# Six edits at the seams of a two-layer transformer kernel: input by tiles, one weight chunk in halves, first key columns behind the last expert, norm statistics by bank, output in halves

## The chip, the cores and the metric

The kernel runs on one core of one Trainium2 chip. The metric is the device time in microseconds (us) of one execution, as a median over several. A core has five engines with queues of their own: TensorE (PE, matrix products, its weight loads shown apart as PEld), VectorE (DVE), ScalarE (ACT), GpSimd (POOL) and SyncE (SP). They meet only through semaphores. SP and POOL issue the DMAs here, and the same 16 DMA engines move the bytes of both. PE's accumulators are eight PSUM banks of 128 x 512 floats.

## The reference, cut to what matters

Two decoder layers on x of 256 tokens by 1024, all in float32:

```python
def reference(x, ...):
    for i in range(2):
        x = layer_norm(ALPHA * x + mixer_i(x), ln1_g, ln1_b)
        x = layer_norm(ALPHA * x + moe_ffn(x, ...), ln2_g, ln2_b)
    return x

# mixer_0: x @ w_in (1024 x 1720) feeds sparse attention (8 heads) and latent attention (8 heads), then w_out
# mixer_1: q, k, v = split(x @ w_qkv (1024 x 3072)); rope on q and k; 16 heads of causal attention; then w_out
# moe_ffn: sigmoid router, 64 experts (1024 -> 256 -> 1024, SwiGLU), top 8 of each token, and one shared expert
# layer_norm: (x - mean) * rsqrt(var + 1e-5) * g + b over the 1024 columns
```

## The kernel before, in words

The 256 tokens stand as NT = 2 tiles of 128 rows. Each engine's program is written out by hand, in the order in which it runs. There is no scheduler: what an engine does next is the next instruction of its own program, once its semaphore waits are met.

**Weights of the mixers.** They come in 18 numbered chunks of up to 2 MB, through a ring `mring` of MR = 3 slots; chunk n lies in slot n % 3. POOL issues them in order of number (`columns`, L507), and before each it waits, in `next_chunk` (L498), until the product that used the slot last (list `LAST_USE`) is done. Chunks 0 to 3 are the columns of `w_in`. Chunks 9 to 14 are `w_qkv` in pieces of 512 columns, in the order q, k, v of heads 0 to 7 and q, k, v of heads 8 to 15. Chunks 15 and 16 are `w_out`, 17 the router. Chunk 9 alone is issued by SP (L486), right behind the last expert's weights of layer 0. Chunks 10 and 11 wait in POOL for `experts_done` (L540), since slots 1 and 2 hold parts of the expert stage until then: copies of the tokens (`xh`, `xl`), gathered tokens (`xg`, two buffers of eight tiles) and `yl`. `CHUNKS` says by how much a chunk raises its slot's semaphore.

**Start.** SP loads `ident` (64 KB, the head of `table`), x (1 MB, one DMA), and, after chunk 0 has landed, the masks and the rest of `table` (517 KB, with the rotary tables). PE turns x by transposes (`transposed`, L589; one record in the trace each), ACT copies tile 0 and DVE tile 1 into `xT`, and PE then makes `product(0, "proj", c)` (L610) for chunks c = 0 to 3. One product of one tile and 512 columns is 8 `matmul` calls; each shows as two records of 128x512, so 16 in all. Products go to PSUM banks 1 and 0 in turn (`work_items`): tile 0 of chunk 0 to bank 1, tile 1 to bank 0, tile 0 of chunk 1 to bank 1 again. A bank comes free when its result was taken. The result of chunk 0 is taken by the rope on DVE (L1463 to L1466), which waits for the table (L1569).

**Expert stage.** It runs in pairs of experts in a hardware loop, 32 pairs a layer. SP loads gate, up and down weights (1 MB each) into a ring of slots as PE releases them. At the end PE scatters the last pair into four banks that hold the layer's sum, bank 4 + 2t + n for token tile t and column half n: first n = 0 for both tiles, then, after DVE's split of that half (L1844), n = 1 (L1082). It then signals `window_done` once (L1195).

**Norm behind the experts.** DVE waits for `window_done` (L1908), signals `experts_done`, and runs `norm_tile` (L1532) for tile 0 and then tile 1: two `bn_stats` (L1538), `bn_aggr`, var, ACT's square root (L1259), two multiplications of half a tile (L1549), reciprocal, and one last operation over the tile (L1553) that signals `x_ready`. In layer 0 the result is layer 1's x; in layer 1 SP stores it, one DMA for each tile (L490).

**Layer 1's projections.** PE's order is: transposes of tile 0, product of chunk 9 (q) for tile 0, transposes of tile 1, chunk 10 (k) for tile 0, then tile 1 of both, then chunk 11 (v) for tile 0:

```python
                    transposed(1, "xT", 0)
                    turned("xT", 0)
                    product(1, "proj", 0, xT, 9, 512, [0])
                    transposed(1, "xT", 1)
                    product(1, "proj", 1, xT, 10, 512, [0])
                    turned("xT", 1)
                    product(1, "proj", 0, xT, 9, 512, [1])
                    product(1, "proj", 1, xT, 10, 512, [1])
```

ACT copies the transposes of tile 0 (and, in layer 1, of tile 1), and in its program these copies stand behind the square roots of both tiles.

## Time and profile before

| | before |
|---|---|
| median of 3 runs | 1327.64 us (1326.90 to 1329.48) |
| the profiled execution, its own time | 1329.82 us |
| its span, first to last instruction | 1328.0 us |
| mean granted clock of TensorE | 0.988 |
| PE busy | 1230.2 us, 93% |
| DVE busy | 387.6 us, 29% |
| ACT busy | 286.2 us, 22% |
| HBM read, mean over the span | 447.34 MB, 338 GB/s |
| chain that ended last | PE 61%, DMA 30%, DVE 3% |

All times of rows are us from the start of the span, unless a duration is marked ns. An "xN" is a number of instructions merged into a row. A bracket at a row's end is the engine's idle time just before it and what ended that. Matmul ends are modelled, so neighbouring rows of PE can overlap by some 0.1 us.

### The profile page before, as it was taken

Reading aid. Unit: us, or ns where it says so; the run is one execution under the profiler, and the core shown is the slowest. Engines: PE = TensorE matmul, PEld = TensorE weight load, DVE = VectorE, ACT = ScalarE, POOL = GpSimd, SP = SyncE. Lnnn points to the kernel's source line nnn. Section 1 sums busy time; section 2 is a strip of 40 time slices with the busy share of each in tenths; the row PEclk is TensorE's granted clock in tenths of the full one; section 3 lists DMA queues with packets and bytes.
Section 4 is the critical chain, followed back from the end, with each engine's and each line's share of the span. In section 5 each row is a group of like instructions: output and inputs, shape, how many; then the busy total and the mean of one; then the engine's idle time right before and its main releaser. Section 6 shows DMA issues by size and latency. Waiting matters only on the chain.

```text
span 1328.0 us, 17165 instructions
## 1 busy us (share of the span) xinstructions
PE 1230.2 (93%) x6506; PEld 562.8 (42%) x6506; DVE 387.6 (29%) x858; ACT 286.2 (22%) x716; POOL 29.7 (2%) x39
## 2 busy tenths in 40 slices
PE   7977999999999999898979999999999999998985
PEld 3565583434433333333334556534434333333332
DVE  1566471221221122211132535522112212221114
ACT  0244321221221122111110332222112211211111
POOL 1100000000000000000001000000000000000000
PEclk9998999999999999999989999999999999999998
DMA  9830187999999999999984316689999999999995
GB/s 333 270 127 10 40 341 285 390 417 417 417 416 417 419 418 418 416 417 415 406 343 154 136 69 250 244 352 415 417 417 416 417 418 418 418 417 416 417 412 199
DMA packets 86222, 449.31 MB, mean 338 GB/s; under 512 B 7280, under 2 KB 7408, under 8 KB 54928
## 3 DMA queue, kind: packets, MB, share of 16 engines
q1 hardware_dynamic: 77280, 414.04, 76.7%
q0 software_dynamic: 8880, 34.38, 7.5%
q8 instruction: 47, 0.77, 0.2%
q14 instruction: 15, 0.12, 0.0%
HBM read 447.34 MB, written 1.05 MB: 338 GB/s over the span
## 4 chain that ended last, share of the span: by engine, by line
PE 61%; DMA 30%; DVE 3%; SPq 3%; issue 2%; ACT 1%; DVEq 0%; POOLq 0%
DMA ring<-in_l_exp_up_dram 28%; PE bank L1060 24%; PE bank L616 9%; PE bank L1071 7%; PE bank L935 4%; PE bank L1017 3%; PE bank L1093 2%; PE bank L955 2%; SPq L369 1%; DMA mring<-in_l_w_qkv_dram 1%; PE bank L640 1%; PE bank L666 1%; SPq L434 1%; PE bank L1169 1%; PE bank L627 1%
## 5 line engine op out<-in xcount | busy, mean ns | idle before, releaser
L1060 PE MATMUL bank<-ring,xg 128*64 128x512 f32 x2016 | 452.7, 594 | 39.4 <-DMA ring<-in_l_exp_up_dram 39.4
L1060 PEld LDWEIGHTS bank<-ring,xg 128*64 128x64 f32 x2016 | 151.5, 137 | 334.0 <-issue 298.9
L1071 PE MATMUL bank<-ring,pt_sb 128*64 128x512 f32 x1008 | 233.8, 598 | 7.3 <-ACT pt_sb L1384 7.3
L1830 DVE SCALAR_TENSOR_TENSOR mix<-bank,gate_of,mix 128x256 f32<-128x256 f32 x64 | 31.0, 484 | 443.0 <-ACT mix L1377 443.0
L616 PE MATMUL bank<-mring,xT 128*128 128x512 f32 (+1 forms) x320 | 135.9, 582 | 6.5 <-DMA mring<-in_l_w_qkv_dram 3.1
L1844 DVE TENSOR_TENSOR yl<-bank,yh 128x512 fp32r<-128x512 f32 x128 | 88.5, 692 | 159.1 <-ACT yh L1390 159.1
L1377 ACT ACTIVATE mix<-bank 128x256 f32<-128x256 f32 x64 | 24.6, 384 | 463.2 <-PE bank L1060 463.2
L1071 PEld LDWEIGHTS bank<-ring,pt_sb 128*64 128x64 f32 x1008 | 68.7, 136 | 129.5 <-issue 120.1
L1390 ACT ACTIVATE yh<-bank 128x512 fp32r<-128x512 f32 x128 | 76.4, 597 | 184.8 <-PE bank L1071 184.8
L616 PEld LDWEIGHTS bank<-mring,xT 128*128 128x128 f32 x320 | 60.7, 196 | 73.9 <-issue 69.0
L1838 DVE COPY xg<-bank 128x512 f32<-128x512 f32 x64 | 43.9, 691 | 125.1 <-PE bank L1017 125.1
L1017 PE MATMUL bank<-sel,xh 128*128 128x256 f32 x256 | 77.2, 326 | 2.3 <-DVE sel L1817 0.9
L1017 PE MATMUL bank<-sel,xl 128*128 128x256 f32 x256 | 65.4, 280 | 0.0
L1093 PE MATMUL bank<-yh,selT 32*128 32x512 f32 x496 | 62.9, 496 | 0.0
L935 PE MATMUL bank<-mring,mix 128*128 128x512 f32 x128 | 57.2, 595 | 2.2 <-ACT mix L1255 2.2
L1017 PEld LDWEIGHTS bank<-sel,xh 128*128 128x128 f32 x256 | 48.2, 188 | 25.0 <-issue 22.8
L1373 ACT ACTIVATE xg<-bank 128x512 f32<-128x512 f32 x64 | 38.2, 597 | 71.6 <-PE bank L1017 71.6
L1093 PE MATMUL bank<-yl,selT 32*128 32x512 f32 x496 | 49.5, 388 | 0.0
L1017 PEld LDWEIGHTS bank<-sel,xl 128*128 128x128 f32 x256 | 48.5, 190 | 0.5 <-issue 0.5
L1093 PEld LDWEIGHTS bank<-yh,selT 32*128 32x128 f32 x496 | 23.7, 181 | 58.8 <-issue 51.6
L1384 ACT ACTIVATE pt_sb<-bank 128x256 f32<-128x256 f32 x64 | 24.5, 383 | 50.1 <-PE bank L1033 48.0
L935 PEld LDWEIGHTS bank<-mring,mix 128*128 128x128 f32 x128 | 23.4, 190 | 27.8 <-issue 25.2
(224 smaller groups left out, 867.0 us busy)
## 6 DMA issues: line engine op xcount, KB each, us to landing
ring<-in_l_exp_down_dram SPq DMA_DIRECT2D x126, 1024.0 KB, 18.5
ring<-in_l_exp_gate_dram SPq DMA_DIRECT2D x118, 1024.0 KB, 15.0
ring<-in_l_exp_up_dram SPq DMA_DIRECT2D x118, 1024.0 KB, 17.3
mring<-in_l_w_qkv_dram POOLq DMA_DIRECT2D x5, 2048.0 KB, 8.9
mring<-in_l_w_out_dram POOLq DMA_DIRECT2D x4, 2048.0 KB, 8.4
ring<-in_l_exp_gate_dram SPq DMA_DIRECT2D x16, 512.0 KB, 14.4
ring<-in_l_exp_up_dram SPq DMA_DIRECT2D x16, 512.0 KB, 15.8
mring<-in_l_w_in_dram POOLq DMA_DIRECT2D x3, 2048.0 KB, 15.5
```

The costliest lines, as they stand in the source:

```text
L616: ins = mm(w[:, 0:width], src[:, k, t * P:(t + 1) * P], m[:, k, :], start=(k == 0), stop=(k == KD - 1))
L935: ins = mm(w[:, :], mixT[:, k, t * P:(t + 1) * P], m[:, k, :], start=(k == 0), stop=(k == KD - 1))
L955: ins = mm(s_bank[b][:, j * T + t * P:j * T + (t + 1) * P], mat[:, k, j * P:(j + 1) * P], xT[:, k, t * P:(t + 1) * P], start=(k == 0), sto ...
L1017: ins = mm(cols[:, t], part[t][:, k, :], sel[buf][:, t, :], start=(part is xh), stop=(part is xl))
L1060: ins = mm(bank[1][b * CAP:(b + 1) * CAP, :], xg[buf][k][:, c:c + CAP], wgu(s)[:, :, k, :], start=(k == 0), stop=(k == KD - 1))
L1071: ins = mm(s_bank[n][b * CAP:(b + 1) * CAP, :], comb[:, buf, j * P + b * CAP:j * P + (b + 1) * CAP], wd(s)[:, j, n * 512:(n + 1) * 512], s ...
L1093: ins = mm(bank[4 + 2 * t + n][:, :], selT[seats, buf, t * P:(t + 1) * P], part[seats, n * 512:(n + 1) * 512], start=False, stop=False, sk ...
L1373: act.activation(xg[buf][k][:, :], src[:, :], cp).then_inc(S["xg_even"], 1)
L1390: act.activation(yh[:, n * 512:(n + 1) * 512], s_bank[n][:, :], cp).then_inc(S["y_part"], 1)
L1830: stt(h_sb, bank[1][:, FF:2 * FF], gate_of[:, j:j + 1], sil, ALU.mult, ALU.mult).then_inc(S["h_ready"], 1)
L1838: dve.tensor_copy(xg[buf][k][:, :], src[:, :]).then_inc(S["xg_odd"], 1)
L1844: tt(yl[:, c], s_bank[n][:, :], yh[:, c].bitcast(F32), ALU.subtract).then_inc(S["y_split"], 1)
```

## The change

The diff, cut: the declarations of semaphores are left out, and so are four further places where a chunk's number 11 to 14 is replaced by `QKV_CHUNK[n]`.

```diff
-LAST_USE += [(1, "proj", c, 1) for c in range(6)] + [(1, "out", 0, 1), (1, "out", 1, 1), (1, "router", 1)]
+LAST_USE += [(1, "proj", c, 1) for c in (0, 2, 1, 3, 5, 4)] + [(1, "out", 0, 1), (1, "out", 1, 1), (1, "router", 1)]
...
+CHUNKS = [16] * 4 + [32, 96, 16, 16, 32] + [0, 16, 0] + [16] * 5 + [32]
+QKV_CHUNK = (9, 11, 10, 12, 14, 13)
...
-        xg_at = [[home["xT"] + 2 * D * i for i in range(4)] + [slot1 + 4 * D + 2 * D * i for i in range(4)],
-                 [home["x"] + 2 * D * i for i in range(4)] + [slot2, slot2 + 2 * D, home["xg6"], home["kfull"] + 3 * D]]
+        xg_at = [[home["xT"] + 2 * D * i for i in range(4)] + [slot2, slot2 + 2 * D, home["xg6"], home["kfull"] + 3 * D],
+                 [home["x"] + 2 * D * i for i in range(4)] + [slot1 + 4 * D + 2 * D * i for i in range(4)]]
...
         @block.sync
-            sp.dma_start(x[:, :, :], A["x"][0].rearrange("(t p) d -> p t d", p=P)).then_inc(x_in, 16)
+            for t in range(NT):
+                sp.dma_start(x[:, t, :], A["x"][0, t * P:(t + 1) * P, :]).then_inc(x_in[t], 16)
...
                     sp.wait_ge(experts_done, 1)
+                    sp.wait_ge(chunk_in[10 % MR], CHUNK_VALUE[10])
                 load_gate_up(0, A[pre + "sh_gate"], A[pre + "sh_up"])
...
-                    sp.dma_start(mring[:, 0, :].rearrange("p (k n) -> p k n", k=KD),
-                                 A[p_names[1] + "w_qkv"][:, 0:512].rearrange("(p k) n -> p k n", k=KD)).then_inc(first_qkv_in, 16)
+                    for at, landed in ((0, first_q_in), (D, first_k_in)):
+                        sp.dma_start(mring[:, 2 * at // D, :].rearrange("p (k n) -> p k n", k=KD),
+                                     A[p_names[1] + "w_qkv"][:, at:at + 512].rearrange("(p k) n -> p k n", k=KD)).then_inc(landed, 16)
             for t in range(NT):
-                sp.wait_ge(x_ready, 3 * NT + t + 1)
-                sp.dma_start(out[0, t * P:(t + 1) * P, :], x[:, t, :]).then_inc(out_done, 16)
+                for n in range(2):
+                    c = slice(n * 512, (n + 1) * 512)
+                    sp.wait_ge(out_ready, 2 * t + n + 1)
+                    sp.dma_start(out[0, t * P:(t + 1) * P, c], x[:, t, c]).then_inc(out_done, 16)
...
         @block.gpsimd
-                    for a, w in IN_CHUNKS:
+                    s = next_chunk()
+                    for half, landed in enumerate((first_half_in, chunk_in[s])):
+                        ks = slice(4 * half, 4 * half + 4)
+                        pool.dma_start(mring[:, s, :].rearrange("p (k n) -> p k n", k=KD)[:, ks],
+                                       A[pre + "w_in"][:, 0:512].rearrange("(p k) n -> p k n", k=KD)[:, ks]).then_inc(landed, 16)
+                    for a, w in IN_CHUNKS[1:]:
                         columns(A[pre + "w_in"], a, w)
...
-                    for n in range(1, 6):
-                        columns(A[pre + "w_qkv"], (n % 3) * D + (n // 3) * 512, 512)
+                    for n in (2, 1, 3, 5, 4):
+                        if n == 1:
+                            next_chunk()
+                        else:
+                            columns(A[pre + "w_qkv"], (n % 3) * D + (n // 3) * 512, 512)
...
         @block.tensor
+            def product_of_halves(l, chunk):
+                m = mring[:, chunk % MR, :].rearrange("p (k n) -> p k n", k=KD)
+                w = open_work((l, "proj", 0, 0))
+                for kh in range(2):
+                    if l == 0 and kh == 0:
+                        pe.wait_ge(first_half_in, 16)
+                    else:
+                        chunk_landed(pe, chunk)
+                    copied((l, "xT", 0, kh))
+                    for k in range(4 * kh, 4 * kh + 4):
+                        ins = mm(w[:, :], xT[:, k, 0:P], m[:, k, :], start=(k == 0), stop=(k == KD - 1))
+                close_work(ins, (l, "proj", 0, 0))
+            def keep_clock(n):
+                for _ in range(n):
+                    mm(bank[0][:, :], identb[:, :], maskb[:, :], start=True, stop=True)
...
-            pe.wait_ge(x_in, 16)
             pe.wait_ge(ident_in, 16)
+            for i in range(8):
+                pe.transpose(bank[0][:, i % 4 * P:(i % 4 + 1) * P], ident, ident)
...
-                    for t in range(NT):
-                        turned("xT", t)
-                        product(0, "proj", 0, xT, 0, 512, [t])
+                    product_of_halves(0, 0)
+                    turned("xT", 1)
+                    product(0, "proj", 0, xT, 0, 512, [1])
...
+                    keep_clock(12)
                     transposed(1, "xT", 0)
-                    turned("xT", 0)
-                    product(1, "proj", 0, xT, 9, 512, [0])
+                    product_of_halves(1, QKV_CHUNK[0])
                     transposed(1, "xT", 1)
-                    product(1, "proj", 1, xT, 10, 512, [0])
+                    product(1, "proj", 1, xT, QKV_CHUNK[1], 512, [0])
...
                                 ins = mm(bank[4 + 2 * t + n][:, :], selT[:, buf, t * P:(t + 1) * P],
                                          part[:, n * 512:(n + 1) * 512], start=False, stop=False, skip_group_check=True)
-                    return ins
+                            ins.then_inc(S["window_done"], 1)
...
         @block.vector
-                stt(x[:, t, :], x[:, t, :], rstd[:, 0:1], lnp[:, 1, :], ALU.mult, ALU.add).then_inc(x_ready, 1)
+                if not last:
+                    stt(x[:, t, :], x[:, t, :], rstd[:, 0:1], lnp[:, 1, :], ALU.mult, ALU.add).then_inc(x_ready, 1)
+                else:
+                    for n in range(2):
+                        c = slice(n * 512, (n + 1) * 512)
+                        stt(x[:, t, c], x[:, t, c], rstd[:, 0:1], lnp[:, 1, c], ALU.mult, ALU.add).then_inc(out_ready, 1)
...
-                    dve.wait_ge(S["window_done"], w + 1)
+                    for n in range(2):
+                        for t in range(NT):
+                            dve.wait_ge(S["window_done"], w * 4 + (2 * n + t + 1))
+                            ins = dve.bn_stats(stat[:, t, 6 * n:6 * n + 6], bank[4 + 2 * t + n][:, :])
+                    ins.then_inc(S["stats_taken"], 1)
+                    dve.wait_ge(S["stats_taken"], w + 1)
                 dve.engine_nop().then_inc(experts_done, 1)
                 for t in range(NT):
-                    norm_tile(t, lambda n, t=t: bank[4 + 2 * t + n][:, :])
+                    norm_tile(t, lambda n, t=t: bank[4 + 2 * t + n][:, :], stats=False, last=(l == 1))
```

Chunk 10 is now v of heads 0 to 7 and chunk 11 k; chunk 13 is v of heads 8 to 15 and chunk 14 k. Line numbers of the changed kernel lie 9 to 53 above those of before.

PE's program at the layer seam, before: the end of the expert loop (L1186), transposes (L598), the products of `w_qkv` (L616).

```order
1035 L1186 REGISTER_ALU
1036 L1186 COMPARE_AND_BRANCH
1037 L598 MATMUL bank<-cst,x 128x128 x8
1038 L616 MATMUL bank<-mring,xT 128x512 x8
1039 L598 MATMUL bank<-cst,x 128x128 x8
1040 L616 MATMUL bank<-mring,xT 128x512 x32
```

The same place in the changed kernel: L657 is `keep_clock`, L651 `product_of_halves`, L618 the transposes, L636 the other products.

```order
1037 L1226 REGISTER_ALU
1038 L1226 COMPARE_AND_BRANCH
1039 L657 MATMUL bank<-maskb,identb 128x512 x12
1040 L618 MATMUL bank<-cst,x 128x128 x8
1041 L651 MATMUL bank<-mring,xT 128x512 x8
1042 L618 MATMUL bank<-cst,x 128x128 x8
1043 L636 MATMUL bank<-mring,xT 128x512 x32
```

Twelve products of bf16 constants stand between the expert loop and the transposes. The products themselves keep their places.

DVE's program behind the last expert of layer 1, before: the two splits (L1844), the loop's end (L1888, L1909), then the norm of both tiles.

```order
807 L1844 TENSOR_TENSOR yl<-bank,yh 128x512
808 L1888 REGISTER_ALU
809 L1888 COMPARE_AND_BRANCH
810 L1909 ISA
811 L1538 BN_STATS stat<-bank 128x6 x2
812 L1540 BN_AGGR mv<-stat 128x2
813 L1543 TENSOR_SCALAR var<-mv 128x1
814 L1549 SCALAR_TENSOR_TENSOR x<-bank,mv,lnp 128x512 x2
815 L1552 RECIPROCAL rstd<-std 128x1
816 L1553 SCALAR_TENSOR_TENSOR x<-x,rstd,lnp 128x1024
817 L1538 BN_STATS stat<-bank 128x6 x2
818 L1540 BN_AGGR mv<-stat 128x2
```

The same place in the changed kernel (L1891 is the split, L1958 the statistics, L1582 the aggregation).

```order
813 L1891 TENSOR_TENSOR yl<-bank,yh 128x512
814 L1957 ISA
815 L1958 BN_STATS stat<-bank 128x6
816 L1957 REGISTER_ALU
817 L1958 BN_STATS stat<-bank 128x6
818 L1957 REGISTER_ALU
819 L1958 BN_STATS stat<-bank 128x6
820 L1957 REGISTER_ALU
821 L1958 BN_STATS stat<-bank 128x6
822 L1935 REGISTER_ALU
823 L1935 COMPARE_AND_BRANCH
824 L1961 ISA
```

All four statistics now stand ahead of the loop's end and of the signal `experts_done` (the last ISA row); the two of tile 1 no longer stand between the two tiles' norms.

POOL's queue in layer 1, before, with the semaphores it waits for (`work_full` is raised by a finished product).

```order
25 L509 DMA mring<-in_l_w_qkv_dram 128x8x512 [waits work_full1,experts_done,work_full0]
26 L509 DMA mring<-in_l_w_qkv_dram 128x8x512 [waits work_full1]
27 L509 DMA mring<-in_l_w_qkv_dram 128x8x512 [waits work_full0]
28 L509 DMA mring<-in_l_w_qkv_dram 128x8x512 [waits work_full1] x2
29 L517 DMA lnp<-in_l_ln_g_dram 128x1024 [waits ln_used]
```

The same queue in the changed kernel.

```order
26 L522 DMA mring<-in_l_w_qkv_dram 128x8x512 [waits work_full1,experts_done,work_full0]
27 L522 DMA mring<-in_l_w_qkv_dram 128x8x512 [waits work_full0,work_full1]
28 L522 DMA mring<-in_l_w_qkv_dram 128x8x512 [waits work_full1] x2
29 L530 DMA lnp<-in_l_ln_g_dram 128x1024 [waits ln_used]
```

One load of `w_qkv` has left the queue (SP issues it). The load of chunk 13 waits for the last product of v, where it waited for that of k, and chunk 14 stands behind it.

## Rows read from the trace of the kernel before

**Rows 1.** Chain of waits, expert stage of layer 0: start, us, what.
```profile
571.58 0.34 SPq L369
...
573.02 21.27 DMA ring<-in_l_exp_up_dram
...
594.43 7.10 PE bank L1060 x32
```

**Rows 2.** Chain of waits at the start.
```profile
1.26 10.55 DMA mring<-in_l_w_in_dram
11.95 29.40 PE bank L616 x64
```

**Rows 3.** Timeline at the start: start, us, engine, line, operation, [idle before <-releaser].
```profile
6.44 3.42 PE L598 MATMUL bank<-cst,x 128*128 128x128 f32 x16 [6.44 <-DMA x<-in_x_dram]
...
22.60 0.18 DVE L1570 TENSOR_SCALAR seats<-cst 128x32 f32<-128x32 f32 x1 [11.78 <-DMA cst<-in_table_dram]
...
24.07 0.69 DVE L1466 TENSOR_TENSOR ring<-tmp 128x512 f32<-128x512 f32 x1
...
27.73 0.69 DVE L1463 TENSOR_TENSOR tmp<-bank,cst 128x512 f32<-128x512 f32 x1 [2.97 <-PE bank L616]
```

**Rows 4.** Stretches: width, busy us of PE, PEld, DVE, ACT, POOL, clock, DMA share, GB/s.
```profile
0.00:6.00 6.00, 0.00 (x0) 0.00 (x0) 0.00 (x0) 1.28 (x1) 3.02 (x7) 1.00 0.65 200
6.00:8.00 2.00, 1.56 (x8) 1.56 (x8) 0.00 (x0) 0.41 (x1) 0.00 (x0) 1.00 1.03 420
```

**Rows 5.** Timeline of PE, ACT and DVE at the layer seam.
```profile
672.56 1.97 PE L598 MATMUL bank<-cst,x 128*128 128x128 f32 x8 [4.86 <-DVE x L1553]
675.45 8.55 PE L616 MATMUL bank<-mring,xT 128*128 128x512 f32 x16 [0.92 <-ACT xT L1214]
683.84 1.05 PE L598 MATMUL bank<-cst,x 128*128 128x128 f32 x8
...
674.18 0.20 ACT L1259 ACTIVATE std<-var 128x1 f32<-128x1 f32 x1 [4.27 <-DVE var L1543]
...
665.76 0.69 DVE L1844 TENSOR_TENSOR yl<-bank,yh 128x512 fp32r<-128x512 f32 x1 [1.03 <-ACT yh L1390]
667.94 1.29 DVE L1538 BATCH_NORM_STATS2 stat<-bank 128x6 f32<-128x512 f32 x2 [1.49 <-PE bank L1082]
```

**Rows 6.** Chain of waits behind the layer seam.
```profile
668.49 19.47 DMA mring<-in_l_w_qkv_dram
...
688.01 29.43 PE bank L616 x64
...
718.31 6.87 PE bank L616 x16
```

**Rows 7.** Timeline of SP behind the last expert of layer 0.
```profile
645.36 0.67 SPq L486 DMA_DIRECT2D mring<-in_l_w_qkv_dram  x1
```

**Rows 8.** DMA issues from 640 to 655, 665 to 673 and 758 to 763: KB each, median us from issue to landing.
```profile
mring<-in_l_w_qkv_dram SPq DMA_DIRECT2D x1, 2048.0 KB, 23.3
...
mring<-in_l_w_qkv_dram POOLq DMA_DIRECT2D x2, 2048.0 KB, 23.8
...
mring<-in_l_w_out_dram POOLq DMA_DIRECT2D x1, 2048.0 KB, 8.5
```

**Rows 9.** Timeline of PE across two idle stretches of layer 0's mixer.
```profile
81.98 2.82 PE L775 MATMUL bank<-mring,mix 128*128 128x384 f32 x8 [2.70 <-ACT mix L1214]
...
103.91 4.52 PE L784 MATMUL bank<-mring,mix 128*128 128x512 f32 x6 [2.59 <-DVE ring L1673]
```

**Rows 10.** Timeline of POOL and PE where w_out is loaded and used, layer 1.
```profile
779.86 0.56 POOL L547 DMA_DIRECT2D mring<-in_l_router_dram  x1 [17.81 <-PE bank L616]
...
787.51 3.60 PE L935 MATMUL bank<-mring,mix 128*128 128x512 f32 x8
```

**Rows 11.** Timeline of DVE at the end.
```profile
1323.68 1.28 DVE L1553 SCALAR_TENSOR_TENSOR x<-x,rstd,lnp 128x1024 f32<-128x1024 f32 x1
```

**Rows 12.** DMA issues, whole kernel: the stores.
```profile
out_dram<-x SPq DMA_DIRECT2D x2, 512.0 KB, 2.6
```

55 lines of the change are left out of this document (31 added, 24 removed).

## The prediction

> **What bounds the kernel now.** I read the page's slices first: PE is busy in nearly every slice, and the DMA engines run flat out through the expert stages, which are most of the span. So the question is whether time won ahead of an expert stage survives it. The chain of waits says yes: SP's issue follows a release by PE, the landing of those weights follows the issue, PE's next pair follows the landing [rows 1]. The stream is started by PE's own progress, so a PE that arrives some us earlier ends the stage earlier by as much. That leaves the three seams the edits touch, each read in the timeline.
>
> At the start PE waits for x until 6.44 and for chunk 0 of `w_in` until 11.95, then runs 64 records in 29.40 us [rows 2, 3]. Sixteen warm records take 6.87 us, 0.43 each [rows 6]; 64 should take 27.5, so 1.9 us are a stretch at the lower clock (1.2 instead of 2.4 GHz).
>
> At the layer seam PE idles 4.86 us while DVE norms tile 0, comes back at half clock (transposes 1.97 us where the second set takes 1.05, the q product 8.55 instead of 6.87), and then waits until 688.01 for k [rows 5, 6]: POOL issued k only after the experts were done, among eight megabytes of other loads, and it took 19.47 us [rows 6]. The 64 records behind that wait again take 29.43 instead of 27.5 [rows 6]: 1.9 us of cold clock.
>
> At the end the two norms run one behind the other on DVE, and the last store follows.
>
> **The start.** Chunk 0 now lands in halves. By 6.0 us the DMAs have moved 6.0 x 200 GB/s = 1.2 MB [rows 4]. Ident and x are 1.11 MB, so the first half (1.05 MB) is complete after 2.16 MB: 0.96 MB more at 420 GB/s [rows 4], at 8.3. The same count puts the end of the whole chunk (3.21 MB) at about 11.0, and PE saw it at 11.95 [rows 2], so I add 0.8 and have the first half at 9.1. By then PE is through with the transposes of x (16 records, 3.42 us, of which the second tile starts when x is whole, at 6.44 [rows 3]). The eight transposes of ident ahead of them run while x is still on its way, and cost nothing; without that cover they would cost their own 8 x 0.21 = 1.7 us. PE starts its products 2.85 us earlier. Before, both tiles of chunk 0 were done at about 27.5, as DVE's rope of tile 1 started at 27.73 [rows 3]; now at 24.7 with the cold stretch, at 22.8 without it.
>
> Here a new wait comes in. The product of chunk 1, tile 0, goes to the bank of chunk 0, tile 0, which DVE's rope frees. That rope waits for the table, which lands at 22.60, and ends at 24.07 + 0.69 = 24.76 [rows 3]. The table is issued after the whole of chunk 0, which lands no earlier than before. So PE goes on at 24.85 in either case. Queued behind it is all of layer 0's mixer. Gain 27.5 - 24.85 = 2.6 us. Bounds: 0 (the first half lands with the second) and 2.8 (the table a little earlier).
>
> **The layer seam, statistics.** Four statistics on DVE, at half of 1.29 each [rows 5], start when the second split is done, 665.76 + 0.69 = 666.45, and end at 669.05 at the earliest. Before, tile 0's pair ended at 667.94 + 1.29 = 669.23 [rows 5]. The new loop end and its semaphore stand between, so tile 0 is ready when it was, at 672.5, plus or minus 0.2. Tile 1 gains its pair, 1.29 us. That matters to ACT: its copies of tile 0's transposes stand behind tile 1's square root, which ran at 674.18 [rows 5] and will run at about 672.9. `experts_done` comes some 1.2 us later, and with it POOL's next load and SP's shared weights, which now wait for v as well; nothing needs either within 30 us.
>
> **The layer seam, k.** SP issues q at 645.36, and it lands 23.3 later, at 668.7 [rows 7, 8]. K stands behind it in the same queue, 2.1 MB at about 420 GB/s [rows 4], so it lands near 673.7, or 676 if v on POOL's queue takes a share. It moves into a lull: the last expert's weights are in by then. Slot 2 must be free of gathered tokens at that time; for this the two `xg` buffers swap half their tiles, which moves no instruction and costs nothing.
>
> Then PE: transposes from 672.6; ACT's first copy is over 0.6 us behind the first four of them, and the product of halves starts at 674.0 warm (before: 675.45 [rows 5]), takes 6.87 [rows 6], then 0.9 for the second transposes: k starts at 681.8, if the clock stays at 2.4 GHz. The twelve filler products end near 670.3, so PE idles 2.3 us. Two idle stretches of that size went both ways: after 2.70 us eight records of 384 columns took 0.35 each (warm), after 2.59 us six of 512 took 0.75 each, where warm ones take 0.43 [rows 9]. The Trainium skill ("TensorE: Matmul & The Clock Gate", Part 1) says the clock is throttled by default, that activity releases it, and that the monitor runs free of the kernel, so the cold part differs from run to run. By that rule the two outcomes are about equally likely; by the rows, one of two.
>
> I take the drop, since a second short gap (the wait for ACT's copy) follows: it costs what the stretches above cost, 1.6 us, and k starts at 683.4. Gain 688.01 - 683.4 = 4.6, and the 1.9 of the cold stretch behind the wait that goes: 6.5. Bounds: 4.1 (cold as before, and once more behind) and 8.1 (warm).
>
> **Behind it, POOL's order.** The second half of `w_out` takes the slot of v of heads 8 to 15, and so follows the last projection, which POOL saw end at 779.86 [rows 10]; before, it was issued 18 us sooner. At 8.5 us from issue to landing [rows 8] it is there at 788.35; PE used it from 787.51 [rows 10]. A new wait of 0.7 us (bounds 0 and 2), on the path. The second k load stands behind the second v load, and lands some 3 us before its use.
>
> Layer seam: 6.5 - 0.7 = 5.8 us.
>
> **The end.** Tile 1's pair of statistics leaves the chain, 1.29 us [rows 5]. The last operation, 1.28 us [rows 11], is cut in two for each tile: +0.1 each, so 0.2, and 0.1 for the new semaphore. The last store is 256 KB instead of 512, which took 2.6 [rows 12]: at 420 GB/s [rows 4] half of it saves at most 0.6, at least 0; I take 0.4. Gain 1.4 us (bounds 0.9 and 1.7). The Trainium skill ("DMA: Bandwidth & Descriptors", Anatomy of one DMA) speaks against cutting: about 2 us fixed for each DMA beside its bytes; by it the two sizes would take 3.2 and 2.6, a saving of 0.6, since the fixed parts of two stores overlap. By it the gain at the end is 1.6.
>
> **Sum.** 2.6 + 5.8 + 1.4 = 9.8 us. The profiled execution took 1329.82 for a span of 1328.0, 2.2 us above the median; it would take 1320.0. Against the median, 1327.64 - 9.8 = 1317.8.
>
> **Rivals.**
>
> Warm through the seam: the fillers hold the clock. For it: the 2.70 us stretch [rows 9]. Against: the 2.59 us one. 1.6 us more: 1316.2.
>
> The start pays nothing: SP's x and POOL's first half share the engines so that the halves land together. For it: both are in flight at once from 2 us on. Against: by 6.0 us the bytes moved are hardly more than x, so x goes first and the chunk in order behind it [rows 4]. 1320.4.
>
> The gain at k is taken back in the seam: k, sharing with v and the ln parameters, lands as late as k did before. Then only the start, the end and little else is left, less the wait for `w_out`: 2.6 + 1.4 - 0.7 = 3.3, 1324.3; with no gain at the start, no change. For it: k took 19.47 [rows 6]. Against: that was with six megabytes of SP's loads beside it, which now wait for v.
>
> Slower: `w_out`'s second half is late in earnest. POOL's loads at the seam took 23.8 us in the middle of two [rows 8]. If this one did, PE would wait 15.3 us longer than I have it: 1317.8 + 15.3 = 1333.1. It decides from a landing 12.5 us later than 8.5. For it: it is the one load now issued within 8 us of its use. Against: 8.5 us was measured for its like in the same stretch, when SP has nothing in flight.
>
> **How the numbers follow.** Forecast 0.44 (own range 1316.8 to 1319.2), warm 0.29, start without gain 0.13, k late 0.08, `w_out` late 0.03, and 0.03 for something I don't see. The cold stretches of the mixers may fall otherwise, 1.6 us apiece. Range 1313.5 to 1322.0: the low end is all upper bounds less a wait (2.8 + 8.1 + 1.7 = 12.6) and one cold stretch fewer, the high end the start without gain and one more. A measurement of this kernel can't tell less than 0.2% (2.7 us) from none. Faster by more: 0.92. Within: half of the late k, 0.04. Slower: 0.04.
>
> **What would show it.** At the start PE's first 128x512 record near 9.1, and a wait of PE on DVE's rope just before 24.85. At the seam no wait of PE on `w_qkv`, k's product from 681.8 (warm) or 683.4, tile 0 ready when it was relative to the last scatter, then a wait on `w_out` under 2 us. At the end no statistics between the two tiles. I am wrong if PE waits for k or v, if the expert stages get longer, or if the first half lands near 11.8.

## The result: 1.7 us faster instead of 9.8

The changed kernel takes 1325.84 us (median of 20 runs, 1322.43 to 1328.15); the kernel before, in the same runs, takes 1327.51 (20 runs, 1325.2 to 1331.76). The ratio is 0.9984, with an interval of 0.9976 to 0.9992: 1.1 to 3.2 us faster. The forecast was 9.8 us, with 1313.5 as the low and 1322.0 as the high end.

The profiled executions are 1329.82 us (span 1328.0) before and 1325.49 us (span 1323.7) after, 4.3 us apart. The table cuts both spans at the same instructions (of TensorE, and POOL's split of x ahead of the experts) and so says where these 4.3 us come from.

| stretch (us) | before | after | gain |
|---|---|---|---|
| start to the first transposes behind chunk 1's products | 41.19 | 38.68 | 2.5 |
| rest of layer 0's mixer | 142.42 | 142.88 | -0.5 |
| router and experts of layer 0 to the last scatter | 484.09 | 484.35 | -0.3 |
| last scatter to the first transposes behind k | 49.57 | 47.57 | 2.0 |
| from there to the first product with `w_out` | 63.76 | 63.76 | 0.0 |
| rest of layer 1's mixer, with the wait for `w_out` | 50.41 | 51.81 | -1.4 |
| router and experts of layer 1 to the last scatter | 484.25 | 484.18 | 0.1 |
| last scatter to the end | 12.31 | 10.47 | 1.8 |

Start, expert stages and end do what the sum said. The layer seam does not: 2.0 us instead of 6.5. The chain of waits of the changed kernel over that seam (start, us, what):

```profile
664.71 1.19 PE bank L1122 x4
665.90 5.76 issue
671.67 4.25 PE bank L657 x11
675.91 0.89 issue
676.80 0.62 PE bank L618 x4
677.44 0.61 ACT xT L1254
678.05 0.14 issue
678.18 7.11 PE bank L651 x16
685.29 0.89 PE bank L618 x8
686.17 27.47 PE bank L636 x64
```

The last scatter ends at 665.90. L657 is the loop of the twelve fillers, meant to run right behind it. They start 5.76 us later, put down to "issue": no semaphore holds them. They take 4.25 us at half clock, then comes a second, shorter issue gap, and the transposes of tile 0 (L618) start at 676.80. DVE had that tile ready long before (timeline of DVE):

```profile
664.57 2.48 DVE L1958 BATCH_NORM_STATS2 stat<-bank 128x6 f32<-128x512 f32 x4
...
669.24 1.28 DVE L1596 SCALAR_TENSOR_TENSOR x<-x,rstd,lnp 128x1024 f32<-128x1024 f32 x1
670.44 0.20 DVE L1582 BATCH_NORM_AGGREGATE mv<-stat 128x2 f32<-128x12 f32 x1
```

Tile 0 is done at 670.52, 4.6 us behind the scatter. In the kernel before it was done 4.8 us behind it and the transposes followed at once [rows 5]; here they come 6.3 us after it. The wait for k is gone, and with it the cold stretch behind it (27.47 instead of 29.43 [rows 6]).

The granted clock by stretches (width; busy of PE, PEld, DVE, ACT, POOL; clock, DMA share, GB/s):

```profile
666.00:668.00 2.00, 0.00 (x0) 0.00 (x0) 1.73 (x5) 0.20 (x1) 0.16 (x1) 1.00 1.05 388
668.00:670.00 2.00, 0.00 (x0) 0.00 (x0) 1.93 (x4) 0.00 (x0) 0.76 (x1) 0.57 0.75 256
...
672.00:674.00 2.00, 2.00 (x6) 0.76 (x5) 1.59 (x3) 0.00 (x0) 0.00 (x0) 0.50 1.03 395
674.00:676.00 2.00, 1.91 (x7) 0.71 (x5) 0.00 (x0) 0.00 (x0) 0.00 (x0) 0.72 0.83 311
```

The clock falls to its lower level (1.2 GHz) in the gap, before a single filler has run, and comes back while they run. So the product is warm, 7.11 us, but it stands behind transposes that come 6.3 us late.

What happens in the gap stands in the DMA view. One row of it (queue: packets, MB, share of 16 engines), of the changed kernel from 668.3 to 669.3:

```profile
q8 instruction: 1, 0.02, 6.5%
```

And of the kernel before, from 667.4 to 668.4:

```profile
q8 instruction: 1, 0.02, 5.7%
```

A packet of 16 KB on the instruction queue. I read it as program text on its way to TensorE: outside the loops some 180 to 330 matmul and weight-load records of TensorE lie between two such packets, and `e5_block` below moves the stall by moving that text. In the kernel before it starts 0.2 us ahead of the last scatter's end, while the DMA engines are nearly idle (39 GB/s from 667.5 to 668.5). In the changed kernel the loads of q and k fill them (388 GB/s in the row from 666 to 668), and it starts 2.5 us behind the scatter. A second packet follows 5.9 us behind the first, from 674.3 to 675.4, and the second gap ends 1.4 us behind it.

The start and the end, from the timeline:

```profile
9.12 7.31 PE L651 MATMUL bank<-mring,xT 128*128 128x512 f32 x16 [0.18 <-DMA mring<-in_l_w_in_dram]
16.27 7.03 PE L636 MATMUL bank<-mring,xT 128*128 128x512 f32 x16
24.87 13.97 PE L636 MATMUL bank<-mring,xT 128*128 128x512 f32 x32 [1.58 <-DVE ring L1506]
...
1311.89 2.48 DVE L1958 BATCH_NORM_STATS2 stat<-bank 128x6 f32<-128x512 f32 x4
...
1319.83 1.41 DVE L1600 SCALAR_TENSOR_TENSOR x<-x,rstd,lnp 128x512 f32<-128x512 f32 x2
```

The first half of chunk 0 is there at 9.1, and PE waits for the rope until 24.87, as forecast. At the end the statistics stand ahead of both tiles, and DVE's last operation ends at 1321.24, 2.5 us before the span's end.

### The profile page after: what moved, and what is told of

Same layout as the page of the kernel before. It is cut to its first block, busy times and chain, and to the rows that moved or that the text cites. A ratio compares the mean times of both kernels' runs of the same rounds, so it can differ in the third digit from the quotient of the medians.

```text
span 1323.7 us, 17220 instructions
## 1 busy us (share of the span) xinstructions
PE 1231.9 (93%) x6525; PEld 562.6 (43%) x6526; DVE 387.1 (29%) x860; ACT 286.3 (22%) x716; POOL 29.5 (2%) x39
## 4 chain that ended last, share of the span: by engine, by line
PE 61%; DMA 30%; SPq 3%; DVE 3%; issue 2%; ACT 1%; DVEq 0%; POOL 0%; POOLq 0%
DMA ring<-in_l_exp_up_dram 28%; PE bank L1100 24%; PE bank L636 8%; PE bank L1111 8%; PE bank L975 4%; PE bank L1057 3%; PE bank L1133 3%; PE bank L995 2%; SPq L378 2%; SPq L444 1%; PE bank L1209 1%; PE bank L705 1%; PE bank L679 1%; PE bank L666 1%; DMA cst<-in_table_dram 1%
## 5 line engine op out<-in xcount | busy, mean ns | idle before, releaser
L1891 DVE TENSOR_TENSOR yl<-bank,yh 128x512 fp32r<-128x512 f32 x128 | 88.5, 691 | 159.4 <-ACT yh L1430 159.4
L636 PE MATMUL bank<-mring,xT 128*128 128x512 f32 (+1 forms) x288 | 117.1, 562 | 1.9 <-DVE ring L1506 1.6
L636 PEld LDWEIGHTS bank<-mring,xT 128*128 128x128 f32 x288 | 52.9, 190 | 59.2 <-issue 58.9
## 6 DMA issues: line engine op xcount, KB each, us to landing
ring<-in_l_exp_up_dram SPq DMA_DIRECT2D x16, 512.0 KB, 15.7
```

The lines of the kernel that those rows point to most:

```text
L636: ins = mm(w[:, 0:width], src[:, k, t * P:(t + 1) * P], m[:, k, :], start=(k == 0), stop=(k == KD - 1))
L1891: tt(yl[:, c], s_bank[n][:, :], yh[:, c].bitcast(F32), ALU.subtract).then_inc(S["y_split"], 1)
```

## The experiments

Each kernel was timed against the kernel before on the same chip; of that, the medians were 1327.1, 1326.9 and 1327.4 in the three groups of runs. "Behind the scatter" always counts from the end of layer 0's last scatter in that kernel's own trace. Three theories stood for the 5.76 us, named T1 to T3 in the first expectations: T1, the program text behind the loop has to be fetched; T2, leaving the loop costs a fixed time; T3, the fillers wait for the bank they write. The diffs are cut; "..." stands for what is left out.

**No fillers** (`e1_no_fill`)

```diff
-                    keep_clock(12)
                     transposed(1, "xT", 0)
```

> The changed kernel without its twelve filler products ahead of layer 1's transposes. In the trace of the changed kernel PE is idle for 5.8 us behind the last scatter, starts the fillers at 671.67, 1.1 us after tile 0 was ready, runs them at half clock until 676.8, and only then turns tile 0. Theory T1 (PE's code behind the expert loop is not there yet when the loop ends: it is fetched by DMA, behind the loads of q and k) and theory T2 (leaving the loop costs PE a fixed 5.5 us or so): the first transpose now starts some 5.8 us behind the last scatter, where the first filler started, and the time falls by 5.1 us less 1 to 2 us for cold transposes and products: 3 to 4 us under the changed kernel. Theory T3 (the fillers alone wait, for bank 0): the first transpose starts as soon as tile 0 is ready, 4.6 us behind the last scatter, and the time falls by 4 to 6 us. A rival for the whole, T4 (the fillers cost nothing in most executions and the gain went elsewhere): no change within 0.1%.

Measured: 1321.59 us, ratio 0.9963 (0.9949 to 0.9978). PE's timeline:

```profile
670.99 1.94 PE L618 MATMUL bank<-cst,x 128*128 128x128 f32 x8 [5.53 <-DVE x L1595]
672.86 8.92 PE L651 MATMUL bank<-mring,xT 128*128 128x512 f32 x16
681.62 1.05 PE L618 MATMUL bank<-cst,x 128*128 128x128 f32 x8
682.51 1.88 PE L636 MATMUL bank<-mring,xT 128*128 128x512 f32 x4
```

The transposes start 5.5 us behind the scatter, near the 5.8 of T1 and T2 and not at the 4.6 of T3. k starts 17.05 us behind the scatter instead of 20.1, although transposes and product are partly cold. The twelve fillers cost 3 us there. Between the medians lie 4.2 us, but these come from different groups of runs; between the ratios, 0.9963 and 0.9984, lie 2.8. T4, no change, falls.

**The fillers inside the loop** (`e2_fill_in_loop`)

```diff
-                    keep_clock(12)
...
                     scatter(w * PAIRS + (PAIRS - 1), 1)
+                    if l == 0:
+                        keep_clock(12)
```

> The changed kernel with its twelve fillers moved into the body of layer 0's expert loop, right behind the last scatter. T1 and T2: they start with no gap behind the scatter, take 2.6 us at full clock, and the transposes start some 5.8 us behind the scatter (if the code is fetched while they run) or 8.4 us (if only behind them); in the first case with a shorter idle stretch than without fillers, so that the products run warm: 0 to 1.6 us better than without fillers, 3 to 5 us under the changed kernel. T3: the fillers still start late, by 5 us, and nothing is won.

Measured: 1326.54 us, ratio 1.0001 (0.9988 to 1.0014). PE's timeline:

```profile
665.64 2.54 PE L657 MATMUL bank<-maskb,identb 128*128 128x512 bf16 x11
676.45 1.86 PE L618 MATMUL bank<-cst,x 128*128 128x128 f32 x8 [8.27 <-issue]
678.23 9.14 PE L651 MATMUL bank<-mring,xT 128*128 128x512 f32 x16
```

The fillers, whose text is there already, run without a gap and at full clock, so T3 falls. But the transposes come 10.9 us behind the scatter, where the changed kernel has them, and cold, so the expected gain of 3 to 5 us is not there. The second text packet lies at 674.1 to 675.2 here, and the gap ends 1.3 us behind it. That gap was not in T1 as it stood: it speaks for a second block that had to come.

**The kernel before, with fillers** (`e4_before_fill`)

```diff
+                    keep_clock(12)
                     transposed(1, "xT", 0)
                     turned("xT", 0)
```

> The kernel before, with the twelve fillers ahead of layer 1's transposes and nothing else. There SP loads q alone behind the last expert, and the DMA engines stand half idle from 664 to 670. T1: the fillers start earlier than in the changed kernel, 2 to 4 us behind the last scatter, since the fetch has no k load beside it; they are through about when tile 0 is ready, and as k lands at 688 anyway, the time is that of before within 0.1%. T2: they start 5.8 us behind the last scatter as in the changed kernel, delay the first transpose by some 4 us; k hides most of this, 0 to 2 us slower. T3: as T2.

Measured: 1327.6 us, ratio 1.0004 (0.999 to 1.0018). PE's timeline:

```profile
671.92 2.54 PE L623 MATMUL bank<-maskb,identb 128*128 128x512 bf16 x11 [2.99 <-issue]
674.30 1.05 PE L598 MATMUL bank<-cst,x 128*128 128x128 f32 x8
677.99 7.13 PE L616 MATMUL bank<-mring,xT 128*128 128x512 f32 x16 [2.65 <-issue]
```

With idle DMA engines behind the scatter the gap is 2.99 us instead of 5.76: T2 falls. That the gap depends on what the DMA engines move is settled by `e7_q_alone` below. The second gap stands between the transposes and the product here, 1.5 us behind the second packet (675.5 to 676.5). The clock stayed up, and still nothing was gained, as k came from its load at 689.48.

**Chunks 13 and 14 exchanged** (`e3_k2_first`)

```diff
...
-QKV_CHUNK = (9, 11, 10, 12, 14, 13)
+QKV_CHUNK = (9, 11, 10, 12, 13, 14)
...
-                    for n in (2, 1, 3, 5, 4):
+                    for n in (2, 1, 3, 4, 5):
```

> The changed kernel with chunks 13 and 14 exchanged: k of heads 8 to 15 takes v's old slot 1, v of heads 8 to 15 slot 2, so that the second half of w_out again follows the product of k and not the last product. If the wait of 1.1 us that the changed kernel's trace shows on w_out is on the path: 1.1 us less (0.08%) and no wait of PE on w_out in the trace. If that time is taken back behind it (PE waits for ACT or DVE instead): no change, and a new wait of about 1 us within the next 15 us.

Measured: 1324.51 us, ratio 0.9983 (0.997 to 0.9997). That is 1.3 us under the changed kernel's median, but the two ratios to the kernel before, 0.9983 and 0.9984, do not tell them apart. The traces do. The changed kernel has this wait in PE's timeline:

```profile
785.03 3.70 PE L975 MATMUL bank<-mring,mix 128*128 128x512 f32 x8 [1.14 <-DMA mring<-in_l_w_out_dram]
```

Here it is gone, and the stretch with it is 50.40 us, as before, instead of 51.81. The wait that the change brought in at `w_out`, 1.1 us in the timeline and 1.4 in the stretch, came from the order of chunks 13 and 14 alone.

**Where a block of text ends** (`e5_block`)

```diff
-                    keep_clock(12)
...
                     scatter(w * PAIRS + (PAIRS - 1), 1)
+                    if l == 0:
+                        keep_clock(12)
                     with pe.If(w + 1 < windows):
                         start(w + 1)
                         first_octs(w + 1)
+                        if l == 0:
+                            keep_clock(32)
```

> The changed kernel with layer 0's twelve fillers moved into the loop body behind the last scatter (as in e2_fill_in_loop), and 32 more fillers in the branch behind them that the last window skips, so that they are never executed here: they only push the program text behind the loop 64 instructions or more further on. Theory A (TensorE's text comes in 16 KB blocks; what follows the loop stalls where a block ends, and in the changed kernel and in e2_fill_in_loop a block ends at the transposes of x tile 0): the block that comes about 3.1 us behind the last scatter now holds the transposes, the products and more, so the fillers run straight behind the scatter at full clock (2.5 us), the transposes start within 0.6 us of 671.0 (with the first block, or when tile 0 is ready at about 670.1) and not at 676.5, the product of halves starts near 672.3 at full clock (7.1 us), k near 680.5 instead of 688.1; time 1318.7 us (1317.5 to 1320.0), against 1326.5 of e2_fill_in_loop. Rival B (the second gap has nothing to do with where a block ends, and belongs to the loop's end or to the loads that run then): the transposes start at 676.5 again, and the time is 1326.5. Rival C (the end of the block falls in the few instructions between the branch and the transposes): a gap of 8 us stays as well, but with no instruction of TensorE in it; 1326.5.

(The 3.1 us of that text were read 0.6 us too late; by the DMA view it is 2.5, in this kernel too.)

Measured: 1323.12 us, ratio 0.9971 (0.9956 to 0.9986). PE's timeline:

```profile
667.43 2.76 PE L657 MATMUL bank<-maskb,identb 128*128 128x512 bf16 x12
673.09 1.13 PE L618 MATMUL bank<-cst,x 128*128 128x128 f32 x8 [2.89 <-DVE x L1599]
674.55 8.58 PE L651 MATMUL bank<-mring,xT 128*128 128x512 f32 x16 [0.33 <-ACT xT L1257]
```

The scatter ends at 667.60 in this trace. Instructions that are never executed moved the transposes from 10.9 to 5.5 us behind it: theory A holds, and B and C fall. The transposes still start 0.9 us after tile 0 is ready (672.21): the first text packet ends at 671.2. What missed is the clock, 0.53 from 674 to 676 though the fillers had run until 670.2: the product took 8.58 us, k started 16.3 us behind the scatter, and the time is 4.4 us over the expected 1318.7. Against `e2_fill_in_loop`, from which that number was worked out, 1.5 us of this are the cold product (8.58 us instead of 7.1); the rest lies outside the seam: in this trace layer 0's mixer is 1.1 us longer, its expert stage 1.1, and the stretch with the wait for `w_out` 0.5.

**The same, with the exchange and the table first** (`e6_block_k2_table`)

```diff
...
+            sp.dma_start(cst[:, P:N_CONST], table[:, P:N_CONST]).then_inc(table_in, 16)
             sp.dma_start(scratch[:, 0:N_MASK], masks).then_inc(masks_in, 16)
             sp.dma_start(pe_sb[:, :], peT).then_inc(masks_in, 16)
-            sp.dma_start(cst[:, P:N_CONST], table[:, P:N_CONST]).then_inc(table_in, 16)
...
```

> e5_block with two more edits: chunks 13 and 14 of layer 1 exchanged as in e3_k2_first (there 1.3 us, as TensorE no longer waits for w_out), and the rest of the constant table loaded ahead of the masks and the transposed positions on SP's queue, so that the rotation of the queries, for which TensorE waits 1.58 us at 24.87 in the changed kernel, can start earlier. Theory A and additive parts: 1318.7 - 1.3 - 1.2 = 1316.2 us (1315.0 to 1318.0). If the 1.58 us wait is set by VectorE's own work ahead of the rotation and not by the table: 1317.4. If the block theory falls: 1324.

Measured: 1319.32 us, ratio 0.9939 (0.9923 to 0.9954); 3.8 us under `e5_block`, where 2.5 were expected of the two edits. The time itself is over the expected 1315.0 to 1318.0, in part because the seam is cold here too (the product takes 8.38 us). The wait for the rope is gone from PE's timeline:

```profile
9.11 7.95 PE L651 MATMUL bank<-mring,xT 128*128 128x512 f32 x16 [0.18 <-DMA mring<-in_l_w_in_dram]
16.90 20.76 PE L636 MATMUL bank<-mring,xT 128*128 128x512 f32 x48
37.50 1.04 PE L747 MATMUL bank<-cst,ring 128*128 128x128 f32 x8
```

The first transposes behind chunk 1 come at 37.50 instead of 38.68, 1.2 us as expected.

**q alone behind the last expert** (`e7_q_alone`): no fillers, k by POOL after the experts, the order of before.

```diff
...
-                    for at, landed in ((0, first_q_in), (D, first_k_in)):
+                    for at, landed in ((0, first_q_in),):
...
-                    for n in (2, 1, 3, 5, 4):
...
+                    for n in range(1, 6):
...
```

> The changed kernel without fillers, with only the query columns of layer 1's first weights loaded behind the last expert, as before the change; the key columns come by POOL after the experts, in the old order. Theory A (the first block of text waits behind the transfers that fill the DMA engines): they are idle when the last scatter ends, so the block comes within 0.6 us of it, TensorE waits for tile 0 alone and its transposes start within 0.5 us of it (about 4.7 us behind the last scatter, against 5.53 in e1_no_fill), the product of halves about 6 behind it; but k waits for its load until about 22 us behind the scatter, as in the kernel before. So the early load of the key columns is worth what e1_no_fill has over this kernel: about 5.0 us; time 1326.6 us (1325.5 to 1327.8). Rival (the early load hardly matters, since k is held by something else): 1321.6 to 1323.

Measured: 1320.22 us, ratio 0.9954 (0.9937 to 0.9971). PE's timeline:

```profile
671.12 1.97 PE L615 MATMUL bank<-cst,x 128*128 128x128 f32 x8 [4.66 <-DVE x L1592]
673.01 9.18 PE L648 MATMUL bank<-mring,xT 128*128 128x512 f32 x16
...
682.91 27.63 PE L633 MATMUL bank<-mring,xT 128*128 128x512 f32 x64
```

And a row of its DMA view from 666.8 to 667.8 (35 GB/s in all):

```profile
q8 instruction: 1, 0.02, 5.5%
```

One half held: with the engines idle the text comes 0.4 us behind the scatter, and the transposes start within 0.1 us of tile 0 (671.08). TensorE's program has as many records here as in `e1_no_fill`, where the text came 2.5 us behind the scatter; between the two the loads differ. The other half fell, by 6.4 us of time: k does not wait. Its load, issued by POOL at 668.4, takes 9.4 us instead of 19.47 [rows 6]. What differs for k from the kernel before is a line of the change that the sum did not price: SP now holds the shared experts' weights, and the expert weights behind them, until these columns are in. The next two kernels take that apart.

**Only the hold** (`e10_hold_only`): the kernel before with this one line.

```diff
                     sp.wait_ge(experts_done, 1)
+                    sp.wait_ge(chunk_in[10 % MR], 80)
                 load_gate_up(0, A[pre + "sh_gate"], A[pre + "sh_up"])
```

> The kernel before with one wait more: SP issues layer 1's shared expert loads (and the expert loads behind them) only when the first key columns have landed. Theory D (what held k before was not that its load starts late, but that 6 MB of SP's loads share the DMA engines with it): the load of the key columns takes about 9.5 us instead of 19.5, k starts 17.1 us behind the last scatter instead of 20.3, behind the product of the queries and the transposes of tile 1 and no load; time 1327.0 - 3.2 = 1323.8 us (1322.8 to 1325.0). Rival (the early load was what counted, and e7_q_alone gained elsewhere): 1326 to 1327.5; or, slower, if the shared experts' weights, now some 9 us later, come too late: 1328 and more, with a wait for them behind the router.

Measured: 1325.48 us, ratio 0.9982 (0.9968 to 0.9996). PE's timeline:

```profile
669.62 1.97 PE L599 MATMUL bank<-cst,x 128*128 128x128 f32 x8 [4.85 <-DVE x L1554]
672.51 8.59 PE L617 MATMUL bank<-mring,xT 128*128 128x512 f32 x16 [0.92 <-ACT xT L1215]
680.94 1.05 PE L599 MATMUL bank<-cst,x 128*128 128x128 f32 x8
681.83 27.63 PE L617 MATMUL bank<-mring,xT 128*128 128x512 f32 x64
```

The loads of these columns among the DMA issues between 640 and 700 (KB each, median us from issue to landing):

```profile
mring<-in_l_w_qkv_dram POOLq DMA_DIRECT2D x3, 2048.0 KB, 9.5
```

k starts 17.06 us behind the scatter instead of 20.3, and takes 27.63 us instead of 29.43: theory D holds to 0.1 us in the trace. The medians give 1.9 us (0.5 to 4.2 by the ratio), within which the expected 3.2 lie, though the time is 0.5 us over the expected range.

**Only the early load** (`e11_no_hold`): `e1_no_fill` without the hold.

```diff
                     sp.wait_ge(experts_done, 1)
-                    sp.wait_ge(chunk_in[10 % MR], CHUNK_VALUE[10])
```

> e1_no_fill (the changed kernel without fillers) without SP's wait for the key and value columns ahead of the shared experts' loads: the key columns still come early, behind the last expert. Theory D: early load and held-back loads do the same thing, either is enough for k; k starts 17 us behind the scatter as in e1_no_fill, and only the value columns land later (about 20 us behind their issue instead of 9.1), which k's 27.6 us cover; the wait for w_out stays near 0.8 us. Time 1321.6 us (1320.6 to 1322.8). Rival (the loads that now fill the DMA engines delay the program text of TensorE or the value columns): slower by 1 to 4 us, with a wait of TensorE for the value columns near 710.

Measured: 1322.63 us, ratio 0.9966 (0.9953 to 0.998). k starts 17.17 us behind the scatter. So of the two, hold and early load, either is enough and both add nothing: 20.3 us with neither, 17.06, 17.17, and 17.05 with both. A small part of the rival was there: the second text packet, among full DMA engines, stops the product once, in PE's timeline:

```profile
672.82 3.32 PE L650 MATMUL bank<-mring,xT 128*128 128x512 f32 x4
676.43 5.42 PE L650 MATMUL bank<-mring,xT 128*128 128x512 f32 x12 [0.29 <-issue]
```

**The start alone** (`e8_start_only`) and **the end alone** (`e12_end_only`), each put into the kernel before.

```diff
...
+            for t in range(NT):
+                sp.dma_start(x[:, t, :], A["x"][0, t * P:(t + 1) * P, :]).then_inc(x_in[t], 16)
...
+                    product_of_halves(0, 0)
...
```

> The kernel before with the start of the change alone: x in two transfers by tile, the first chunk of w_in in two halves and the product of halves, the eight transposes that warm the clock. The prediction gave the start 2.6 us; the changed kernel's trace shows 2.5 us at the end of the first chunk's second product and 1.8 us at the last scatter of layer 0. If all of it reaches the end: 1327.1 - 1.8 to 2.5 = 1324.6 to 1325.3 us. Rival (it is given back inside layer 0, where TensorE's clock falls in other gaps or a load ends last): 1326.5 to 1327.3.

```diff
...
+                    for n in range(2):
+                        c = slice(n * 512, (n + 1) * 512)
+                        stt(x[:, t, c], x[:, t, c], rstd[:, 0:1], lnp[:, 1, c], ALU.mult, ALU.add).then_inc(out_ready, 1)
...
```

> The kernel before with the end of the change alone: at layer 1's end the statistics of the norm by bank as the scatters finish, the last scaling and the store of each tile in halves. The prediction gave the end 1.4 us; in the changed kernel's trace the stretch behind the last scatter is about 1.85 us shorter than in the kernel before. If so: 1327.0 - 1.85 = 1325.2 us (1324.6 to 1325.8); by the prediction 1325.6. Rival (the stores' fixed time sets the end, and the halves give nothing): 1327.0.

Measured: 1325.76 us, ratio 0.9992 (0.998 to 1.0004), and 1326.42 us, ratio 0.9997 (0.9983 to 1.0011). By the ratios these are gains of 1 us and of 0.4, and neither interval leaves out zero or the expected 1.8. The traces are sharper: the first transposes behind chunk 1 come at 39.29 instead of 41.19 (39.38 to 42.31 in the three other kernels with the old start, as the cold stretch falls), and the stretch behind the last scatter is 10.50 us instead of 12.31. The times can't confirm either term.

**What beats both** (`e9_best`): `e7_q_alone`, the table first, and 16 fillers in the loop with the same 32 behind them in the skipped branch.

```diff
...
                     scatter(w * PAIRS + (PAIRS - 1), 1)
+                    if l == 0:
+                        keep_clock(16)
                     with pe.If(w + 1 < windows):
                         start(w + 1)
                         first_octs(w + 1)
+                        if l == 0:
+                            keep_clock(32)
```

> e7_q_alone with two additions: the table ahead of the masks (in e6_block_k2_table the first product of chunk 1 ended 1.2 us earlier by it), and 16 fillers in layer 0's loop body behind the last scatter, with 32 more in the branch that the last window skips, so that no block of program text ends at the transposes. Theory A: the fillers end about 3.7 us behind the scatter at full clock, the transposes start when tile 0 is ready (4.7 behind the scatter) or up to 1 us later, and transposes and product of halves run at full clock (1.05 and 7.1 us instead of 1.97 and 9.18); k starts about 13.5 us behind the scatter instead of 16.5. Time 1320.2 - 1.2 - 3.0 = 1316.0 us (1314.5 to 1318). Rival (the clock falls all the same, as in e5_block, where the product took 8.58 us though fillers had run to 2.9 us before the transposes): only the table's part, 1318.5 to 1319.2.

Measured: 1315.38 us (6 runs, 1314.15 to 1318.18), ratio 0.9914 (0.9893 to 0.9935): 12 us under the kernel before, as expected; 10.5 under the changed one's median, 9.3 by the two ratios. PE's timeline:

```profile
666.63 3.40 PE L654 MATMUL bank<-maskb,identb 128*128 128x512 bf16 x15
671.22 1.16 PE L615 MATMUL bank<-cst,x 128*128 128x128 f32 x8 [1.19 <-DVE x L1596]
672.71 7.10 PE L648 MATMUL bank<-mring,xT 128*128 128x512 f32 x16 [0.33 <-ACT xT L1254]
679.65 1.05 PE L615 MATMUL bank<-cst,x 128*128 128x128 f32 x8
680.54 27.63 PE L633 MATMUL bank<-mring,xT 128*128 128x512 f32 x64
```

Two stretches of it, with the columns as above (the clock is the third figure from the end):

```profile
672.00:674.00 2.00, 1.67 (x7) 0.87 (x6) 1.93 (x4) 1.06 (x2) 0.00 (x0) 1.00 0.98 393
674.00:676.00 2.00, 2.00 (x6) 0.95 (x5) 0.31 (x1) 0.00 (x0) 0.00 (x0) 1.00 1.04 403
```

The text comes 0.4 us behind the scatter, under the fillers; PE waits 1.19 us for tile 0 and 0.33 for its first copy, and the clock stays at 2.4 GHz. k starts 14.0 us behind the scatter (expected 13.5). The stretch behind the scatter is 41.45 us, 8.1 us shorter than in the kernel before. That is what the prediction had for a warm seam, but reached without the early load of k and with the fillers inside the loop.

## Why the prediction was wrong, step by step

**The fillers: the step that failed.** "The twelve filler products end near 670.3" took it that PE issues them right behind the last scatter, as nothing in the diff holds them there. That is 2.6 us behind the scatter of the kernel before; in the changed kernel they ended 10.0 us behind its scatter, at 675.9, because they first waited 5.76 us for program text and then ran cold. So k started 20.1 us behind the scatter, where the prediction had 15.7 and the kernel before has 20.3, and the seam's gain became 2.0 us instead of 6.5. None of the three signs of being wrong that the prediction named came (PE waits for neither k nor v, the expert stages differ by 0.3 us at most, the first half is there at 9.1); a wait of PE ahead of the fillers was not among them. The place of the gap could have been seen in the trace of before: PE's 4.86 us ahead of the transposes stand under DVE [rows 5], the releaser that came last, and the text packet hides beneath it at no cost. With work put there that does not wait for DVE, the hidden wait is the one that counts. That is the reading that `e4_before_fill` makes visible: 2.99 us of issue in the same kernel with the fillers added.

The Trainium skill ("Runtime: NRT & Kernel Launch", Instruction fetch mechanics) says it: text is fetched by DMA in blocks of 16 KB, ahead of use as long as it is sequential, and a branch to a block that is not at hand makes the engine wait for that fetch. The traces agree: a packet of 0.02 MB at the loop's end in every kernel, and, where PE waits for one, PE back 1.3 to 2.2 us behind its end. It should have been a rival: a fetch of 3 to 6 us, with the fillers behind it.

**k.** That PE no longer waits for k held, and so did the cold stretch behind that wait (27.63 us instead of 29.43). The reason was half of it: not the early load but either of two things, and the one line that holds SP's loads is enough (`e10_hold_only`). The prediction had the argument in hand, as it set k's 19.47 us [rows 6] against "six megabytes of SP's loads beside it", and used it only to discount a rival. The early load has a price of its own: it keeps the DMA engines full when the text is due.

**The clock.** The prediction took a drop of 1.6 us between fillers and transposes. The clock fell before the fillers, which then ran cold themselves; transposes and product were warm. The outcome that it called warm is what `e9_best` shows.

**Statistics.** Held: behind the scatter tile 0 is ready 0.2 us earlier (4.6 instead of 4.8), within what was allowed, and tile 1 1.5 us earlier (7.8 instead of 9.3).

**w_out.** Right in kind. The new wait of 0.7 us (0.8 by the prediction's own times, 788.35 less 787.51) measured 1.1, and the stretch grew by 1.4: the load took 8.9 us from issue to landing instead of 8.5.

**The start.** 2.6 forecast, 2.5 in the trace, with the first half at 9.1 and the wait for the rope until 24.87 as given. That the 9.1 fits so well is partly luck: the same count puts the whole chunk at 10.8 and not at 11.0, so that its lag against the trace is 1.2 us and not 0.8, and the first half would come near 9.5. As PE waits for the rope in either case, nothing hangs on it.

How much reaches the end varies with the clock. In the 14 traces of this case PE's idle time in the rest of layer 0's mixer is always 15.2 to 15.5 us, but its busy time there, for the same number of instructions, goes from 125.8 us at a mean granted clock of 0.98 (`e10_hold_only`) to 130.0 at 0.94 (`e6_block_k2_table`). Both kernels compared here have 0.96, with 127.2 and 127.4 us, so between these two traces the start's gain survives but for 0.5 us. With the old start the four traces show 0.96 to 0.98, with the new one five of ten show less than 0.96. That could take back part of the gain; so few traces do not show it.

**The end.** 1.4 forecast, 1.8 in the trace. DVE's last operation comes 1.26 us earlier behind the scatter (8.01 instead of 9.27 us), as summed; the stretch from there to the end shrank from 3.04 to 2.46 us, by the 0.6 that the prediction had as the most that the store could save. (A store of 256 KB takes 2.1 us from issue to landing, one of 512 KB 2.6 [rows 12]; the 2.6 and 3.2 that the prediction worked out for them are both too long.)

**The sum.** With the measured terms it is 2.5 + 2.0 - 1.4 + 1.8 = 4.9, less 0.6 in the mixer and the experts: the 4.3 between the two profiled executions. Of the 5.5 us by which this falls short of 9.8, the late fillers are 4.5, and the wait for `w_out` 0.7.

The medians say 1.7 (1.1 to 3.2). The profiled execution of before lay 2.3 us above the median of its 20 runs and that of after 0.35 below, which is the other 2.7. The prediction took a sum made on one execution from a median. What lifted that execution is open: its mean granted clock, 0.988, is that of the other runs of this kernel (0.988 to 0.989 on average), so its cold stretches do not show it. The time lies near the 1324.3 of the rival in which k comes late, but by another way, as k did not wait.

## What to carry to other kernels

Behind a hardware loop the first thing an engine waits for may be its own program text: look for a packet on the instruction queue near the loop's end before you put work there, put work that must run at once inside the loop, and see that the loads in flight leave room for the fetch. When a load on the path is slow, first hold back the loads beside it that nobody needs yet; that is one wait, and it may do what an earlier issue does. A releaser named in the profile is only the last of several: ask what the next one would be.

## What the runs showed of the hardware

- Text for TensorE came in packets of 16 KB that take about 1 us. Behind the loop the first started 0.2 us before to 0.4 us behind the last scatter's end with idle DMA engines, and 2.5 us behind it when the loads of q and k ran at 390 GB/s; the second started 5.9 us behind the first in that case.
- Where a block ends in the text decides which instruction stalls: 64 and more instructions that were never executed moved a stall of 8.27 us away from the transposes.
- In the changed kernel the clock fell to 1.2 GHz between 668 and 670, when PE had been idle since 665.9, and in `e5_block` from 674 on although fillers had run until 670.2 and transposes from 673.1. With gaps of 1.19 and 0.33 us in `e9_best` it stayed at 2.4 GHz.
